# A two-layer hybrid decoder on eight cores: weight loads, state copies, x traffic and one norm moved in the order of the work

## What was changed

- The pooling weights of the first layer are loaded once the ring is first full, those of the second layer at up step 12 of unit 2, instead of behind the first gate tile of units 0 and 3.
- The samples' old states are copied into H after the eighth state-space step, under a semaphore of their own that the output pieces wait for; before, the copy was the start of `sample_state`, and the output pieces waited for its end.
- Three of the four first GLU tiles are loaded behind down tiles 6, 8 and 10, the fourth behind gate tile 0; before, all four stood behind down tile 3.
- SyncE issues the stores of the pooling history after the stores and loads of x instead of ahead of them.
- The last norm is computed at merge column 1 instead of 2, and its scaling at columns 2 and 3 instead of 3 and 4.

```diff
 def pe_order():
-            if m == 2 and v - 1 >= NBLK:
+            if m == 1 and v - 1 >= NBLK:
                 yield ("norm", "f", v - 1)
...
+    s_hs0 = sem("dve_H_samples")
...
                 load_tables(1, s_tld)
                 load_toep(1, s_tld)
-            if v < NU and is_last(v):
-                e.wait_ge(s_usn, lay(v) + 1)
-                e.dma_start(out=o_pp[:, lay(v)], in_=uh[:, :, 1:16]).then_inc(s_opp, 16)
-                e.dma_start(out=o_psn[:, lay(v)], in_=usn[:]).then_inc(s_opp, 16)
             nt = 2 * half(u)
...
             if u + 2 < NU:
                 load_x(u + 2)
+            if v < NU and is_last(v):
+                e.wait_ge(s_usn, lay(v) + 1)
+                e.dma_start(out=o_pp[:, lay(v)], in_=uh[:, :, 1:16]).then_inc(s_opp, 16)
+                e.dma_start(out=o_psn[:, lay(v)], in_=usn[:]).then_inc(s_opp, 16)
...
             if i == NRING - 1:
                 e.dma_start(out=Sel[:], in_=sel_d).then_inc(s_sel, 16)
-            if kind == "gate" and k == 0 and blk(u) == 0:
-                if u > 0:
-                    e.wait_ge(s_pm, 40 * u)
-                e.dma_start(out=wP[:], in_=pool_w[lay(u)]).then_inc(s_wp, 16)
-            if (kind == "dn" and k == 3 and u + 1 < NU) or (kind == "gate" and k == 0 and u == 0):
+                e.dma_start(out=wP[:], in_=pool_w[0]).then_inc(s_wp, 16)
+            if kind == "up" and k == 12 and u + 1 == NBLK:
+
+                e.wait_ge(s_pm, 40 * NBLK)
+                e.dma_start(out=wP[:], in_=pool_w[1]).then_inc(s_wp, 16)
+            if kind == "gate" and k == 0 and u == 0:
                 for m in range(4):
-                    load_glu(u + 1 if kind == "dn" else 0, m)
+                    load_glu(0, m)
+            if kind == "dn" and u + 1 < NU and k in (6, 8, 10):
+                load_glu(u + 1, (k - 6) // 2)
+            if kind == "gate" and k == 0 and u > 0:
+                load_glu(u, 3)
...
             if is_last(v):
-                e.wait_ge(s_hsn, lay(v) + 1)
+                e.wait_ge(s_hs0, lay(v) + 1)
...
             for m in range(KT):
-                if m == 2 and v - 1 >= NBLK:
+                if m == 1 and v - 1 >= NBLK:
                     stats("f", v - 1)
...
-                if v - 1 >= NBLK and m == 2:
+                if v - 1 >= NBLK and m == 1:
                     root("f", v - 1)
...
         def sample_state(v):
             cb = chunks(v)
-            e.wait_ge(s_h0, 16 * (lay(v) + 1))
-            e.tensor_copy(out=H[:, :, :, CH:cb], in_=h0s[:]).then_inc(s_dc, 1)
-            tick()
...
             elif k in (7, 8):
                 turn_out(v, 0, k - 7)
+                if k == 8 and is_last(v):
+                    e.wait_ge(s_h0, 16 * (lay(v) + 1))
+                    e.tensor_copy(out=H[:, :, :, CH:CB], in_=h0s[:]).then_inc(s_hs0, 1)
...
-                    if m in (3, 4):
+                    if m in (2, 3):
                         for i in range(4):
-                            scale("f", v - 1, 4 * (m - 3) + i)
+                            scale("f", v - 1, 4 * (m - 2) + i)
```

## The program it belongs to

```python
for l in range(DEPTH):                                   # DEPTH = 2
    h = rmsnorm(x, norm1_g[l])
    proj = h @ w_in[l]                                   # u_pool | u_ssm | gate logits pool | gate logits ssm
    y_pool, hp = pool_mixer(u_pool, st_pool[l], start_pos, pool_w[l], pool_scale[l])
    y_s, hr, hi = ssm_mixer(u_ssm, st_re[l], st_im[l], ...)
    z = gelu(y_s); zz = z @ w_glu[l]
    y_ssm = zz[..., :D_MODEL] * sigmoid(zz[..., D_MODEL:])
    x = x + (sigmoid(g_pool) * y_pool + sigmoid(g_ssm) * y_ssm) @ w_out[l]
    h2 = rmsnorm(x, norm2_g[l])
    up = h2 @ w_up[l]; g, v = up[..., :D_FF], up[..., D_FF:]      # D_MODEL = 1024, D_FF = 2816
    x = x + (gelu(causal_dwconv3(g, st_conv[l])) * v) @ w_down[l]
y = rmsnorm(x, norm_f_g)                                  # returned with the new states
```

## Where the time went without the edit

| | |
|---|---|
| time, median of 3 runs | 1927.93 us (1922.07 to 1928.43) |
| the profiled execution's own time, beside its span | 1933.78 us, 1931.9 us |
| spans of the eight cores | 1913.1 to 1931.9 us |
| TensorE busy (matmul) | 1711.5 us, 89% |
| VectorE, ScalarE, GpSimd busy | 59%, 31%, 10% |
| gate matmuls (L770) | 250.3 us in 1536, or 0.16 us each |
| time of the packets of the software queue (weights) | 57.1% of the 16 engines' span |
| time of the packets of the hardware queue (SyncE) | 13.6% |

### Profiler output for the unedited kernel

The page is one execution under the profiler, slowest core; times in us unless marked ns, Lnnn a source line. Parts: engine busy times, 40 slices in busy tenths (PEclk is TensorE's granted clock), DMA queues, the critical chain, the costliest instruction groups (busy, mean ns, idle before and its releaser), DMA issues.

```text
span 1931.9 us, 31340 instructions; the slowest of 8 cores (1913.1 to 1931.9 us)
## 1 busy us (share of the span) xinstructions
PE 1711.5 (89%) x11672; PEld 1092.5 (57%) x11680; DVE 1131.6 (59%) x1538; ACT 604.8 (31%) x778; POOL 183.9 (10%) x350
## 2 busy tenths in 40 slices
PE   3447899999999898899997999999899899989976
PEld 1224566666666465566654666666566566646643
DVE  7896458644558643468732557834557835556612
ACT  3534533322333211333320333332333222323300
POOL 1000011011011011000010101011000011001100
PEclk8758899999999899999998999999899999989987
DMA  8717697699476499675589866576767558636793
GB/s 190 147 56 185 146 129 109 98 159 193 88 123 107 78 178 199 132 121 102 92 97 115 195 99 114 102 126 108 184 102 119 99 98 129 148 60 109 109 71 87
DMA packets 138082, 237.00 MB, mean 123 GB/s; under 512 B 77328, under 2 KB 77456, under 8 KB 136336
## 3 DMA queue, kind: packets, MB, share of 16 engines
q0 software_dynamic: 49824, 167.56, 57.1%
q1 hardware_dynamic: 88112, 67.44, 13.6%
HBM read 366.16 MB, written 28.63 MB: 204 GB/s over the span
## 4 chain that ended last, share of the span: by engine, by line
PE 66%; DVE 15%; DMA 11%; issue 4%; ACT 3%; SPq 1%; DVEq 0%; ACTq 0%; POOL 0%; POOLq 0%
PE pm L838 13%; PE pm L843 12%; PE pm L860 11%; PE pm L770 9%; DMA wr<-down_tiles 5%; PE pm L708 5%; PE pm L804 5%; PE pm L779 4%; DVE T L1117 2%; PE pside L690 2%; DVE cb L1120 2%; DMA scrx<-X 2%; DMA X<-scrx 1%; DVE Z L1117 1%; DMA wP<-pool_w 1%
## 5 line engine op out<-in xcount | busy, mean ns | idle before, releaser
L838 PE MATMUL pm<-h,wr 128*128 128x346 bf16 (+1 forms) x2112 | 346.5, 316 | 19.2 <-DVE a_ff L1117 14.0
L860 PE MATMUL pm<-a_ff,wr 128*128 128x344 bf16 (+1 forms) x2112 | 328.1, 320 | 23.8 <-DMA wr<-down_tiles 23.8
L843 PE MATMUL pm<-h,wr 128*128 128x344 bf16 (+1 forms) x2112 | 335.6, 311 | 0.0
L1120 DVE SCALAR_TENSOR_TENSOR cb<-pm,vecs,cb 128x688 f32<-128x688 f32 (+1 forms) x264 | 247.7, 938 | 141.5 <-ACT cb L1084 94.9
L860 PEld LDWEIGHTS pm<-a_ff,wr 128*128 128x128 bf16 x2112 | 211.4, 100 | 139.5 <-issue 26.8
L838 PEld LDWEIGHTS pm<-h,wr 128*128 128x128 bf16 x2112 | 202.2, 98 | 139.3 <-issue 31.1
L843 PEld LDWEIGHTS pm<-h,wr 128*128 128x128 bf16 x2112 | 206.0, 98 | 109.9
L770 PE MATMUL pm<-h,wr 128*128 128x344 bf16 (+1 forms) x1536 | 250.3, 318 | 19.7 <-ACT tz L1018 19.7
L770 PEld LDWEIGHTS pm<-h,wr 128*128 128x128 bf16 x1536 | 153.2, 100 | 102.3 <-issue 21.6
L1100 ACT ACTIVATE cb<-cb 128x688 f32<-128x688 f32 (+1 forms) x132 | 103.1, 781 | 336.4 <-DVE cb L1120 336.4
L1117 DVE TENSOR_TENSOR a_ff<-cb,pm 128x688 bf16<-128x688 f32 (+1 forms) x132 | 115.5, 875 | 87.9 <-ACT cb L1100 66.9
(11 more groups left out here) (174 smaller groups left out, 1527.0 us busy)
## 6 DMA issues: line engine op xcount, KB each, us to landing
wr<-up_tiles POOLq DMA_DIRECT2D x132, 512.0 KB, 6.1
wr<-down_tiles POOLq DMA_DIRECT2D x66, 512.0 KB, 8.2
wr<-gate_tiles POOLq DMA_DIRECT2D x48, 512.0 KB, 10.0
wr<-u_tiles POOLq DMA_DIRECT2D x24, 512.0 KB, 6.4
wG<-glu_tiles POOLq DMA_DIRECT2D x48, 256.0 KB, 11.3
wr<-out_tiles POOLq DMA_DIRECT2D x24, 512.0 KB, 6.2
X<-x_tT SPq DMA_DIRECT2D x16, 344.0 KB, 9.2
scrx<-X SPq DMA_DIRECT2D x16, 344.0 KB, 20.1
```

The lines of the kernel that those rows point to most:

```text
L838: ins = e.matmul(p_g[:, hi, 0:n + 2], lhsT=wt[:, k, 0:128], rhs=h2[:, k, hi * n:hi * n + n + 2], start=k == 0, stop=k == KT - 1)
L843: ins = e.matmul(p_v[:, hi, 0:n], lhsT=wt[:, k, 128:256], rhs=h2[:, k, 2 + hi * n:2 + hi * n + n], start=k == 0, stop=k == KT - 1)
L860: ins = e.matmul(pt[:, hi, 0:n], lhsT=wt[:, f % 16, :], rhs=a_ff[:, k, hi * n:hi * n + n], start=k == 0, stop=k == FT - 1)
L1120: return e.scalar_tensor_tensor(out=out, in0=a, scalar=s, in1=c, op0=op0, op1=op1)
```

## Timing with the edit

The kernel now needs 0.69% less time.

| | before | after |
|---|---|---|
| time, median of 4 runs each | 1926.57 us (1922.07 to 1928.43) | 1909.86 us (1908.39 to 1914.35) |
| ratio, with its 95% interval | | 0.9931 (0.9909 to 0.9953) |
| the profiled execution's own time, and its span | 1933.78 us, 1931.9 us | 1908.39 us, 1906.6 us |
| TensorE busy on the slowest core | 1711.5 us | 1696.0 us |

A forecast was written before the change was run, and what follows sets the result against it. TensorE, busy for 89% of the span, was taken as the bound, so only its waits could be won back: 7 + 4 + 5 + 3 = 19 us at most, taken as 14, giving 1914 us, range 1902 to 1926.

The forecast's parts named there:

- Sample states: Two up halves: the 13.2 us of waits lose their semaphore, but only the piece drawn ahead is gained, 2 to 3 us each: 5 us.
- x ahead of the history: Stores of x before the third merge: TensorE's later stop of 6.4 us vanishes, less some crowding of down weights; counted 4 us.
- The fear that the x stores would hold up the down weights: Down halves: x stores and GLU tiles double 23.8 us of down-weight waits, gains half vanish, about 1942 us; chance of slower 0.09.
- GLU weights: Spread GLU loads: help down-weight waits in two units, but enter the slow stretch before the fourth unit's merge; counted as zero.
- Pooling weights: Wait of 11.3 us for a tile landing in 24.0 us; slow queue, gate tiles around it took 23.3 us; counted 3 us.
- a gate tile just ahead: In the slow queue before the pooling weights: needed at the same moment, so only 3 us of the 11.3 us wait counted.
- Last norm a column sooner: Fifth unit's merge: TensorE stands 8.8 us behind ScalarE; shifting the norm one column, near 8 us, takes about 7 us off.
- The four counts: Gains counted for norm, x order, sample states and pooling weights: 7 + 4 + 5 + 3 = 19 us at most.

## Looking back

### Why the prediction was right, and where its parts were not

The forecast was 1914 us, 14 us less; measured were 1909.86 us, 16.7 us less than before (ratio 0.9931). Two of the five parts made it: the early copy of the sample states, worth 6.5 us, and the x stores moved ahead of the pooling history, worth some 6 us. The kernel before with these two alone had a ratio of 0.9925, and the whole change, beside it on the same chip, 0.9909, with medians 0.2 us apart. The other three parts together change nothing that these runs can measure: the means differ by 2.1 us, give or take 4.3. The 6.5 and the 6 us are read from stages of the traces; neither part was run alone.

- **Sample states, forecast 5 us: right, in size and in mechanism.** The forecast was that the two waits of 13.2 us would not vanish, because VectorE still computes the new states and TensorE soon needs a PSUM buffer that only VectorE frees. The two up halves in question went from 130.6 to 127.5 us and from 129.8 to 126.4, in sum 6.5 us, and every trace with this part shows the same to 0.3 us. In the stretch looked at, on core 4, the wait of 6.8 us turned into one of 4.0 us for VectorE's next product: the 2.8 us of output piece that could be drawn ahead, no more.
- **x ahead of the history, forecast 4 us: right, a little small.** SyncE issues in the order of its program, and before the change it stood waiting for the pooling history while finished columns of x lay ready; with the order undone alone it stood 44 us on the core looked at, the third merge was 72.8 us instead of 62.7, and the ratio 0.9962. With this part and the states alone, the third merge fell from 70.5 to 64.0 us and the down half ahead of it rose by 0.4 us, from 57.7 to 58.1: 6.1 us. The fear that the x stores would hold up the down weights was mostly wrong: with the GLU weights left in their old place the down half rose by those 0.4 us, with the whole change by 3.7.
- **GLU weights, forecast zero: nearly right.** They cost 3.4 us in the second down half (61.5 us against 58.1 with only the two parts) and give 1.3 us back in the merge behind it. What they do in the slow stretch before the fourth unit's merge was not separated.
- **Pooling weights, forecast 3 us: too large as far as these runs can tell, and for another reason.** The step that failed is that a gate tile just ahead would be needed at the same moment. The wait, 11.3 us on the slowest core but 6.6 in the mean over the cores, did go (TensorE waited for gate tiles there for 1.2 to 1.5 us, in the mean over the cores), but then TensorE met the reload of x, which comes no sooner: 77.0 us after the third down half starts before, 84.9 in the first trace of the change. Of the third down half and the fourth merge together the change took 2 us in the first pair of traces (136.0 to 133.9), of which 7.5 us less stand in the one and 5.4 more in the other. With the pooling weights late again the ratio was 0.9927, not to be told from the whole change. What holds the reload is SyncE's queue: ahead of it stand two stores of the convolution state, one of 22 KB in pieces of 8 bytes, and on four of the eight cores, the slowest among them, SyncE stood for 53 to 62 us at one issue, of that store or of the one behind it. With the two stores moved behind x, the kernel had a ratio of 0.9846, the third down half took 52.5 us without any wait, and the fourth merge 63.7; the three other kernels timed beside it have 66.2 to 72.8 and 67.1 to 75.3 there.
- **Last norm a column sooner, forecast 7 us: wrong.** The step that failed is that the wait for the reloaded x would shrink by nearly the whole column. The normalised x was stored and the new x requested 7 us earlier, but the loads then took a median of 13.2 us instead of 9.6 on the core compared, and with the norm a column later again the ratio was 0.9908, no loss that can be measured. In the stage itself some 2 us may remain (means of 73.8 to 77.8 us with the early norm, 76.4 to 78.8 without), within the spread of the traces. Why the loads take longer is not shown.

The four counts make 19 us, and 5 of them were taken off because freed time is partly lost to the next wait. That is what happened, but in two parts and nearly whole: of the 10 us for the norm and the pooling weights hardly any came, while the two parts that did act gave 6.5 and some 6 us for the 5 and 4 counted. That the sum is near is in part luck.

The first pair of traces would have hidden this: it shows 5.0 us less in the merge with the norm and 8.7 us less in the last down half. That down half has the same work in all these kernels but the one with the two small stores moved, which no longer has them beside its weights; in the other seven profiled executions it took 82.4 to 93.1 us, as the mean over the cores.

### What to carry to other kernels

A wait that a trace shows is not what its removal gives: ask first which wait stands behind it on the same engine (here VectorE's next product, and the reload of x), and count only what can be drawn ahead. An in-order queue deserves the same care as an engine: whatever stands in it ahead of a transfer on the path, a wait or a store in tiny pieces, is paid by that transfer. Such a store also has to be kept from the weights, and from the very end: behind the output it made the kernel end 32.8 us after the first store of y instead of about 10. And a stage whose code does not change tells how far two single traces can be compared at all.

### What the runs showed of the hardware

Small stores can hold a queue for very long, and large transfers get slow meanwhile. In the whole change on core 4, between 966 and 1104 us in 40 equal slices of 3.45 us (busy share in tenths, then GB/s):

```profile
DMA  4896999999999999999999969999999999800250
GB/s 50 150 141 20 28 38 58 132 108 89 129 131 148 113 136 105 131 131 127 115 138 98 44 73 220 157 222 238 257 269 259 207 235 298 327 23 0 38 114 0
```

The two state stores are issued from 971 us on and land at 1003 and 1067 us. From the fourth to the seventh slice (976 to 990 us) the engines are busy to 0.6 to 0.9 and more and move 20 to 58 GB/s; up to 1042 us it is mostly 90 to 150, and from 1049 to 1087 us over 200 in most slices. The weight tiles, which are in another queue, suffer with it: with the stores moved, the third down half took 52.5 us, in the kernels timed beside that one 66.2 to 72.8. How they suffer shows on core 1 of the whole change between 976 and 984 us (queue, packets, MB, share of the 16 engines' time; q0 holds the weights, q1 SyncE's transfers):

```profile
q0 software_dynamic: 24, 0.10, 106.1%
q1 hardware_dynamic: 1, 0.00, 0.0%
```

and between 985 and 1040 us with the two stores moved behind x:

```profile
q0 software_dynamic: 2156, 6.56, 76.7%
```

That is 5.7 us for a packet of the weights against 0.3. The Trainium skill, "DMA: Bandwidth & Descriptors", section "Queues, rings and completion order", says that each DMA engine takes turns between the queues that have work for it, a packet at a time. That does not account for these 8 us, in which SyncE's queue of this core moved a single packet: each packet of the weights was itself slow. Other cores moved their small pieces in the same part of their spans; whether these slow core 1 is not shown.

A wait of TensorE can cost more than its own length. With the last norm a column later, core 4 waits 8.7 us from about 1378 us on for the reloaded x; the columns are the stretch, its length, PE, PEld, DVE, ACT and POOL busy with counts, granted clock, DMA share and GB/s:

```profile
1370.00:1380.00 10.00, 7.87 (x54) 5.06 (x52) 3.55 (x4) 1.60 (x3) 0.53 (x1) 1.00 1.05 317
1380.00:1390.00 10.00, 3.45 (x13) 1.81 (x14) 2.48 (x3) 5.55 (x8) 0.00 (x0) 0.50 0.46 175
```

The granted clock is at 0.50 in the second stretch, most of which is the wait, 1.2 GHz, and TensorE is busy for 3.45 us with 13 matmuls there, 0.27 us each, where 54 took 7.87 us, 0.15 us each, in the stretch before. Over the whole span TensorE's matmuls kept it busy for 1692.0 us with the change and for 1701.3 before (means over the cores of the first pair of traces), though their work is the same.
